# Softmax denominators of an attention sweep, inverted in a transposed layout

## The chip, the cores and the metric

The kernel runs on all 8 NeuronCores of one Trainium2 chip, with the same program on each core. The time is the device time in microseconds (us) of the slowest core. Each core takes one half (2048 tokens) of one of the four sequences; nothing passes between cores.

## The reference

One layer of a hybrid encoder on `x` of 4 x 4096 x 1024 in f32:

```
z = rms_norm(h) @ w_in;  q, k, v, xr, xg = split(z)
q, k = per-head rms_norm, 2-D rotary           # 8 query heads, 2 key/value heads of 64
pr = softmax(q k^T / 8);  y_attn = pr v         # bidirectional, all 4096 keys
y_lru = bidirectional_rglru(conv(xr)) * gelu(xg)
h = h + concat(rms_norm(y_attn), rms_norm(y_lru)) @ w_out
h = h + square(relu(rms_norm(h) @ w_up)) @ w_down
h = h + sigmoid(rms_norm(h) @ w_gate) * (p @ w_proj)
return rms_norm(h)
```

The softmax is taken with a fixed bound instead of a row maximum, so its denominator is a plain sum of exponentials over the 4096 keys; the output is the sum of exponentials times v, divided by that sum.

## The kernel before, in words

It is written by hand for five engines, each with its own instruction stream; every wait is a semaphore count. Three parts follow each other on a core: the input projection (keys and values for all 4096 tokens, queries for 2048), the recurrent head group (24 gates with scans), and the sweep with the tails.

**The sweep.** There are 16 units `u`: 4 query blocks of 512 queries (`qb`) times 4 groups `g` of two heads. A unit goes over the keys in 16 slots, two key tiles of 128 each, so the sweep has 256 slots `m` (`PAIRS`), and unit u ends with slot 16u + 15. In a slot TensorE computes the scores of the slot after (`qk`, into PSUM banks 0 to 3) and the products of this slot (`pv`): 8 matmuls with v into bank 4, and 4 with a block of ones into bank 5, which sum the exponentials. ScalarE takes two exponentials of 128 x 1024 in a slot (`exp`), into four buffers `PT`.

Bank 5 then holds the denominators: partitions 0 to 31 (all 32 rows the same) have head 0 summed over the even key tiles, 32 to 63 head 1, 64 to 95 head 0 over the odd tiles and 96 to 127 head 1, with the 512 queries along the columns.

**The end of a unit.** ScalarE copies bank 4 to `y0` and counts `s_ua`. VectorE copies the upper half of bank 5 to `dn`, adds the lower half to it (`sums_out`) and counts `s_ud` twice. The next unit's first matmuls into bank 4 wait for `s_ua`, those into bank 5 for `s_ud` (in `pv`). VectorE then runs `recip`: four reciprocals of 64 x 128 in place, two of them behind the tail units of the unit's first slot and two behind those of the second, and after the last of them four products of 32 x 512 on `y0`, which count `s_y0`. GpSimd squares `y0` (`y_sq`) in slot 16u + 18, for the norm over the four groups (`assq`).

**The tails.** All that follows the sweep for a block of 512 tokens (four blocks `tb`) is cut into units: `assq` (the norm of the attention output), `out`, `up`, `down`, `pgate`, `proj`, and `hssq` (norms), written here as out(tb, d) and so on. `WINDOWS` lays them over slots: for each list of units with their costs in us (`COST`, `gap`), the first and last slot; a unit lands in the slot that its running sum of costs gives (`SLOTS`). tail_units(0) takes slots 67 to 130, tail_units(1) 131 to 194, the first part of the third 195 to 255, and the rest with the fourth runs after the sweep (`LAST`). Blocks 1 and 2 begin with `assq` among the last `pgate` and `proj` units of the block before. The first window, slots 20 to 51, holds the four units `lssq` (slots 20, 28, 36 and 44): the norm of the recurrent output. For these GpSimd squares four tiles of `YLF` into `ylq`, TensorE sums them with ones, ScalarE takes the root as Ln and Exp (`rlt`), and VectorE scales (`GX`).

All engines walk the slots in the same order, each in order: an instruction that waits holds up everything behind it on its engine. Within the sweep the units' results alternate between banks 6 and 7, so a unit's first matmul waits until the unit before the last has been taken out of its bank. The results of `out`, `up`, `down`, `pgate` and `proj` are taken out by VectorE, those of the norms by ScalarE. In the first slot of a unit (m a multiple of 16) TensorE runs the tail units ahead of `pv`, in the others behind it. GpSimd runs, for the tails, the squares of relu (`AT`), and per unit of `out`, `down` and `proj` a square and a sum for the next norm (`sqn`, `sumh`).

Of the kernel before, what the change touches and what calls it, by code (L numbers as in the profile page):

```python
# [5 lines left out]
F32 = mybir.dt.float32  # L6
BF16 = mybir.dt.bfloat16
ALU = mybir.AluOpType
# [139 lines left out]
CUT = THIRD.index(("down", 2, 5, 0))  # L148
WINDOWS = [([("lssq", tb_) for tb_ in range(4)], 20, 52), (tail_units(0), 67, 131), (tail_units(1), 131, 195), (THIRD[:CUT], 195, 256)]

# [56 lines left out]
def build_program():  # L207
# [122 lines left out]
    rr = [G.take(f"rr{i}", 512, F32) for i in range(2)]  # L330
    rr_a = T(nc, "rra", 512, F32, END - 2048 - 64)
    rl = [G.take(f"rl{i}", 512, F32) for i in range(2)]
    gz = [G.take(f"gz{i}", 512, F32) for i in range(2)]
# [6 lines left out]
    def PS(bank, off, dims, p0=0, np_=128):  # L340
        st = psf.ap[0][0]
        return bass.AP(psf.tensor, psf.offset + p0 * st + bank * 512 + off, [[st, np_]] + [list(d) for d in dims])
# [60 lines left out]
    with nc.Block() as block:  # L403
# [70 lines left out]
        def _(e):  # L474
# [115 lines left out]
            def y_sq(u):  # L590

                if u >= 4:
                    e.wait_ge(s_fp, USE["assq", u // 4 - 1] + 1)
                e.wait_ge(s_y0, u + 1)
                square(ysq[u % 4].full(), y0[u % 4].full()).then_inc(s_ysq, 1)
# [65 lines left out]
            for m in range(PAIRS + 3):  # L661
                if m >= 18 and (m - 18) % 16 == 0:
                    y_sq((m - 18) // 16)
                for u in SLOTS[m] if m < PAIRS else []:
                    if u[0] in todo:
                        todo[u[0]](*u[1:])
# [6 lines left out]
        def _(e):  # L673
# [111 lines left out]
            def pv(n):  # L785
# [12 lines left out]
                if kt == 0 and u >= 1:  # L798

                    e.wait_ge(s_ud, 2 * u)  # L800
                for k in range(2):
# [485 lines left out]
        def _(e):  # L1287
            q = Count(q_dve)

            def tt(out, in0, in1, op):  # L1290
                return e.tensor_tensor(out=out, in0=in0, in1=in1, op=op)  # L1291
# [218 lines left out]

            def sums_out(u):

                e.wait_ge(s_pv, 16 * u + 16)
                e.tensor_copy(out=dn[u % 2].c(0, 512, p0=64, np_=64), in_=PS(5, 0, [[1, 512]], p0=64, np_=64)).then_inc(s_ud, 1)
                e.wait_ge(s_ud, 2 * u + 1)
                tt(dn[u % 2].c(0, 512, np_=64), PS(5, 0, [[1, 512]], np_=64), dn[u % 2].c(0, 512, p0=64, np_=64), ALU.add).then_inc(s_ud, 1)

            def recip(u, k):
                if k == 0:
                    e.wait_ge(s_ua, u + 1)  # L1520
                    e.wait_ge(s_ud, 2 * u + 2)
                d_ = dn[u % 2]
                q.on(e.reciprocal(out=d_.c(k * 128, (k + 1) * 128, np_=64), in_=d_.c(k * 128, (k + 1) * 128, np_=64)))  # L1523
                if k == 3:

                    e.wait_ge(q.sem, q.n)
                    for i in range(4):
                        y_ = y0[u % 4].c(0, 512, p0=32 * i, np_=32)
                        i_ = tt(y_, y_, d_.c(0, 512, p0=32 * (i // 2), np_=32), ALU.mult)
                    i_.then_inc(s_y0, 1)  # L1530

# [86 lines left out]
            for m in range(PAIRS + 2):  # L1618
                if m and m % 16 == 0:
                    sums_out(m // 16 - 1)  # L1620
                for u in SLOTS[m] if m < PAIRS else []:
                    if u[0] in todo:
                        todo[u[0]](*u[1:])
                if m >= 16 and m % 16 < 2:
                    recip(m // 16 - 1, 2 * (m % 16))
                    recip(m // 16 - 1, 2 * (m % 16) + 1)
            for u in LAST:
# [146 lines left out]
```

## Time and profile before

Median of three runs 1433.24 us (1432.54 to 1434.91). The profiled execution took 1431.43 us, with a span of 1429.9 us on its slowest core, core 0.

| engine | busy us | share of the span |
|---|---|---|
| TensorE (PE) | 1231.3 | 86% |
| ScalarE (ACT) | 908.1 | 64% |
| VectorE (DVE) | 679.9 | 48% |
| GpSimd (POOL) | 463.6 | 32% |

The spans of the eight cores lie between 1424.5 and 1429.9 us, the granted TensorE clock between 0.954 and 0.959. The sweep runs from 390 us to 1221 us. Up to 556 us it has almost no tails in it. Busy shares are means over stages that are bound by different engines; the chain of work that ended last, and the idle time in front of single instructions, tell which engine a stage waits for.

### The profile page before, as it was taken

The numbers are of one execution on the slowest core, as the hardware profiler recorded it, in microseconds if no ns is written. First come the engines' busy times: TensorE is split into PE (matmuls) and PEld (weight loads), VectorE is DVE, ScalarE is ACT, GpSimd is POOL, SyncE is SP. The second block draws the span as 40 slices with busy tenths as digits, with TensorE's granted clock in tenths as the row PEclk, the third lists the DMA queues.
The fourth block names the chain that finished last, engine by engine and source line by source line (L and its number), as shares of the span: only waits on it lengthen the run. The fifth ranks groups of instructions, "written<-read, shape, count | busy, mean of one in ns | idle before, by whom it ended". The sixth has DMA issues, their size and how long they took to land.

```text
span 1429.9 us, 35803 instructions; the slowest of 8 cores (1424.5 to 1429.9 us)
## 1 busy us (share of the span) xinstructions
PE 1231.3 (86%) x13688; PEld 519.1 (36%) x13688; DVE 679.9 (48%) x930; ACT 908.1 (64%) x1122; POOL 463.6 (32%) x461
## 2 busy tenths in 40 slices
PE   2799999656177778999998899999899999999995
PEld 1355554222022223344443344443333433444442
DVE  1578774788952223424225352331625422564216
ACT  4444567888999898656667765666787667230014
POOL 1456541112002203543123653222374321246314
PEclk9899999878599999999999999999999999999998
DMA  8623569999900060322221253423034242345431
GB/s 208 121 38 46 82 74 112 109 114 108 118 2 1 1 207 32 98 90 108 102 90 61 75 153 108 149 90 120 31 98 149 91 149 88 121 154 178 149 145 60
DMA packets 45235, 144.03 MB, mean 101 GB/s; under 512 B 13456, under 2 KB 22800, under 8 KB 34192
## 3 DMA queue, kind: packets, MB, share of 16 engines
q1 hardware_dynamic: 32480, 110.29, 22.5%
q0 software_dynamic: 12592, 31.46, 18.5%
q8 instruction: 115, 1.88, 0.5%
q14 instruction: 48, 0.39, 0.1%
HBM read 164.81 MB, written 29.36 MB: 136 GB/s over the span
## 4 chain that ended last, share of the span: by engine, by line
PE 68%; ACT 13%; DVE 8%; issue 7%; DMA 1%; POOL 1%; DVEq 0%; ACTq 0%; POOLq 0%
PE ps L675 67%; ACT PT L998 7%; ACT lr L998 2%; ACT L1005 1%; DMA xT<-xT 1%; ACT la L998 1%; DVE y L1291 1%; DVE dn L1523 1%; DVE gz L1291 1%; DVE HF L1476 1%; DVE gz L1297 1%; POOL ylq L482 1%; DVE H L1297 1%; DVE xc L1294 0%; ACT winq L998 0%
## 5 line engine op out<-in xcount | busy, mean ns | idle before, releaser
L998 ACT ACTIVATE PT<-ps,misc 128x1024 bf16<-128x1024 f32 x512 | 536.9, 1121 | 190.4 <-PE ps L675 190.3
L675 PE MATMUL ps<-hb,ring 128*32 128x512 bf16 (+1 forms) x3648 | 229.6, 383 | 6.5 <-DVE gz L1291 4.8
L675 PE MATMUL ps<-AT,ring 128*32 128x512 bf16 (+1 forms) x3040 | 233.1, 379 | 0.0
L675 PE MATMUL ps<-QT,KT 64*128 64x512 bf16 x1024 | 173.1, 392 | 64.4 <-ACT PT L998 59.0
L675 PE MATMUL ps<-PT,VX 128*32 128x512 bf16 x3072 | 218.6, 391 | 0.9 <-DVE dn L1291 0.9
L482 POOL TENSOR_TENSOR AT<-rl 128x512 bf16<-128x512 f32 x128 | 137.3, 1075 | 164.7 <-DVE rl L1294 164.1
L1294 DVE TENSOR_SCALAR rl<-ps 128x512 f32<-128x512 f32 x128 | 88.2, 691 | 183.0 <-PE ps L675 178.0
L1291 DVE TENSOR_TENSOR gz<-ps,rr 128x512 f32<-128x512 f32 x64 | 44.2, 690 | 258.0 <-PE ps L675 255.4
L675 PEld LDWEIGHTS ps<-AT,ring 128*32 128x32 bf16 (+1 forms) x3040 | 106.3, 97 | 114.6 <-issue 1.1
L675 PEld LDWEIGHTS ps<-hb,ring 128*32 128x32 bf16 (+1 forms) x3648 | 103.4, 98 | 115.4 <-issue 17.1
L675 PEld LDWEIGHTS ps<-QT,KT 64*128 64x128 bf16 x1024 | 38.8, 94 | 199.8 <-issue 198.7
L675 PEld LDWEIGHTS ps<-PT,VX 128*32 128x32 bf16 x3072 | 60.9, 96 | 125.2 <-issue 96.7
L675 PE MATMUL ps<-xT,winf 128*128 128x512 bf16 x384 | 94.5, 393 | 9.8 <-DVE winf L1294 5.3
L482 POOL TENSOR_TENSOR sqn<-H 128x512 f32<-128x512 f32 x49 | 50.9, 1039 | 144.7 <-DVE H L1291 116.5
L675 PE MATMUL ps<-XR,dg 128*128 128x512 bf16 x320 | 81.2, 407 | 10.6 <-ACT la L998 10.4
L482 POOL TENSOR_TENSOR ysq<-y 128x512 bf16<-128x512 f32 x16 | 17.6, 1101 | 222.6 <-DVE y L1291 222.6
L998 ACT ACTIVATE hbl<-H,prm 128x512 bf16<-128x512 f32 x16 | 11.4, 721 | 105.9 <-DVE H L1291 105.9
L675 PE MATMUL ps<-hbl,ring 128*128 128x512 bf16 x320 | 70.5, 379 | 0.1
L675 PE MATMUL ps<-xcb,wbd 128*128 128x512 bf16 x96 | 30.0, 412 | 45.3 <-ACT la L998 24.7
L577 POOL CAST xcb<-xc 128x1024 bf16<-128x1024 f32 x16 | 25.3, 1584 | 121.3 <-DVE xc L1294 105.7
L675 PE MATMUL ps<-winq,xT 128*128 128x256 bf16 (+1 forms) x384 | 62.0, 311 | 0.6 <-ACT winq L998 0.6
L615 POOL TENSOR_TENSOR sumh<-sumh,sqn 128x512 f32<-128x512 f32 x42 | 54.0, 1287 | 6.0
(135 smaller groups left out, 1495.8 us busy)
## 6 DMA issues: line engine op xcount, KB each, us to landing
ring<-wbf SPq DMA_DIRECT2D x80, 1024.0 KB, 4.8
wbf<-wst POOLq DMA_DIRECT2D x20, 1024.0 KB, 102.8
H<-xT SPq DMA_DIRECT2D x4, 2048.0 KB, 12.5
xT<-xT POOLq DMA_DIRECT2D x7, 1024.0 KB, 12.0
out<-H SPq DMA_DIRECT2D x24, 256.0 KB, 7.2
wsq<-w_in SPq DMA_DIRECT2D x8, 384.0 KB, 8.1
wsf<-w_in SPq DMA_DIRECT2D x8, 256.0 KB, 8.1
wsg<-w_in SPq DMA_DIRECT2D x8, 256.0 KB, 8.4
```

The costliest lines, as they stand in the source:

```text
L482: return e.tensor_tensor(out=out, in0=in_, in1=in_, op=ALU.mult)
L577: e.tensor_copy(out=xcb[n % 4].full(), in_=xc[n % 4].full()).then_inc(s_xcb, 1)
L615: q.on(e.tensor_tensor(out=sum_h.full(), in0=sum_h.full(), in1=sq_n[d % 2].full(), op=ALU.add))
L675: return e.matmul(out, lhsT=lhsT, rhs=rhs, start=start, stop=stop)
L998: return e.activation(out=out, in_=in_, func=func, **kw)
L1005: e.preload_act_table_set(TABLES[names[0]])
L1291: return e.tensor_tensor(out=out, in0=in0, in1=in1, op=op)
L1294: return e.tensor_scalar(out=out, in0=in0, scalar1=s1, scalar2=None, op0=op0)
L1297: return e.scalar_tensor_tensor(out=out, in0=in0, scalar=scalar, in1=in1, op0=op0, op1=op1)
L1476: e.tensor_tensor_scan(out=o_, data0=a_, data1=u_, initial=init, op0=ALU.mult, op1=ALU.add).then_inc(s_scan, 1)
L1523: q.on(e.reciprocal(out=d_.c(k * 128, (k + 1) * 128, np_=64), in_=d_.c(k * 128, (k + 1) * 128, np_=64)))
```

## The change

`sums_out` and `recip` become one function, `normalise`, which VectorE runs ahead of the tail units of a unit's following slot. It transposes bank 5 in blocks of 32 by 32 into `dn` (128 x 512, out of PSUM) and counts `s_ud`, once a unit now. Afterwards the 32 queries of a block lie on 32 partitions, and of each block of 32 equal columns one is needed: 16 columns in all. Four additions of 32 x 16 (every 32nd column of `dn`) sum even and odd key tiles into the new tile `ds`, one for each 32 partitions of the output; one reciprocal of 128 x 16 follows; a second transpose reads each of the 16 columns 32 times (stride 0) and writes `dn` with 128 x 512; and one product of 128 x 512 goes onto `y0`. There are three waits of VectorE for itself before the second transpose and the product, and the wait for `s_ua` stands before the product.

GpSimd's `y_sq` moves from slot 16u + 18 to 16u + 17, ahead of that slot's tail units. The three tail windows begin one slot sooner; the third keeps its end and has 62 slots for its units instead of 61. The place of the `lssq` units is not touched, nor is the order of the units.

```diff
-WINDOWS = [([("lssq", tb_) for tb_ in range(4)], 20, 52), (tail_units(0), 67, 131), (tail_units(1), 131, 195), (THIRD[:CUT], 195, 256)]
+WINDOWS = [([("lssq", tb_) for tb_ in range(4)], 20, 52), (tail_units(0), 66, 130), (tail_units(1), 130, 194), (THIRD[:CUT], 194, 256)]
...
+    ds = T(nc, "ds", 16, F32, END - 64)
...
-                if m >= 18 and (m - 18) % 16 == 0:
-                    y_sq((m - 18) // 16)
+                if m >= 17 and (m - 17) % 16 == 0:
+                    y_sq((m - 17) // 16)
...
-                    e.wait_ge(s_ud, 2 * u)
+                    e.wait_ge(s_ud, u)
...
-            def sums_out(u):
...
-            def recip(u, k):
...
+            def normalise(u):
+                d_ = dn[u % 2]
                 e.wait_ge(s_pv, 16 * u + 16)
+                e.transpose(out=d_.full(), in_=PS(5, 0, [[1, 512]])).then_inc(s_ud, 1)
+                e.wait_ge(s_ud, u + 1)
+                for i in range(4):
+                    lo = 32 * (i // 2)
+                    q.on(tt(ds.c(0, 16, p0=32 * i, np_=32), d_.v(0, [[32, 16]], p0=lo, np_=32),
+                            d_.v(0, [[32, 16]], p0=64 + lo, np_=32), ALU.add))
+                e.wait_ge(q.sem, q.n)
+                sync(e.reciprocal(out=ds.full(), in_=ds.full()))
+                sync(e.transpose(out=d_.v(0, [[32, 16], [1, 32]]), in_=ds.v(0, [[1, 16], [0, 32]])))
+                e.wait_ge(s_ua, u + 1)
+                tt(y0[u % 4].full(), y0[u % 4].full(), d_.full(), ALU.mult).then_inc(s_y0, 1)
...
                 if m and m % 16 == 0:
-                    sums_out(m // 16 - 1)
+                    normalise(m // 16 - 1)
                 for u in SLOTS[m] if m < PAIRS else []:
                     if u[0] in todo:
                         todo[u[0]](*u[1:])
-                if m >= 16 and m % 16 < 2:
-                    recip(m // 16 - 1, 2 * (m % 16))
-                    recip(m // 16 - 1, 2 * (m % 16) + 1)
```

## Rows read from the trace of the kernel before

**Rows 1.** The page: its first line, and the chain that ended last by engine.
```profile
span 1429.9 us, 35803 instructions; the slowest of 8 cores (1424.5 to 1429.9 us)
...
PE 68%; ACT 13%; DVE 8%; issue 7%; DMA 1%; POOL 1%; DVEq 0%; ACTq 0%; POOLq 0%
```

**Rows 2.** The chain in order of time, 420 to 440 us: start, length, work.
```profile
427.22 3.39 DVE dn L1523 x4
...
434.66 4.00 POOL ylq L482 x4
```

**Rows 3.** Timeline at the end of unit 0: start, us, instruction [idle before, releaser].
```profile
425.64 0.69 DVE L1514 COPY dn<-ps 64x512 f32<-64x512 f32 x1 [14.63 <-PE ps L675]
...
430.71 2.77 DVE L1291 TENSOR_TENSOR y<-y,dn 32x512 f32<-32x512 f32 x4
...
433.63 1.03 POOL L482 TENSOR_TENSOR ysq<-y 128x512 bf16<-128x512 f32 x1 [75.72 <-DVE y L1291]
...
435.73 0.83 PE L675 MATMUL ps<-PT,VX 128*32 128x512 bf16 x12
...
437.29 1.28 ACT L1005 ACT_TABLE_LOAD   x1
438.79 1.90 PE L675 MATMUL ps<-ylq,ones 128*32 128x512 bf16 x16 [2.23 <-POOL ylq L482]
...
440.80 0.60 ACT L998 ACTIVATE rlt<-ps 128x512 f32<-128x512 f32 x1 [2.22 <-PE ps L675]
```

**Rows 4.** Timeline at the end of unit 1.
```profile
466.13 0.69 DVE L1514 COPY dn<-ps 64x512 f32<-64x512 f32 x1 [3.46 <-PE ps L675]
...
476.23 0.83 PE L675 MATMUL ps<-PT,VX 128*32 128x512 bf16 x12
...
481.15 0.60 ACT L998 ACTIVATE rlt<-ps 128x512 f32<-128x512 f32 x1 [3.38 <-PE ps L675]
```

**Rows 5.** Groups by line and shape: count, busy us, mean ns, idle before.
```profile
L1514 DVE COPY dn<-ps 64x512 f32<-64x512 f32 x16 | 11.1, 695 | 48.1 <-PE ps L675 47.7
L1291 DVE TENSOR_TENSOR dn<-ps,dn 64x512 f32<-64x512 f32 x16 | 10.9, 683 | 1.7
L1523 DVE RECIPROCAL dn<-dn 64x128 f32<-64x128 f32 x64 | 55.0, 906 | 1.0
L1291 DVE TENSOR_TENSOR y<-y,dn 32x512 f32<-32x512 f32 x64 | 45.0, 703 | 2.3
L1294 DVE TENSOR_SCALAR misc<-prm 128x8 f32<-128x8 f32 x2 | 0.2, 168 | 8.6 <-DMA gq<-gqk 8.6
L1291 DVE TENSOR_TENSOR fgh<-fgh,rr 128x512 f32<-128x512 f32 x4 | 6.8, 1751 | 3.7 <-ACT rr L998 3.7
L615 POOL TENSOR_TENSOR sumh<-sumh,sqn 128x512 f32<-128x512 f32 x42 | 54.0, 1287 | 6.0
```

**Rows 6.** Timeline around unit 7's end (slots 128 to 132).
```profile
770.64 0.83 PE L675 MATMUL ps<-PT,VX 128*32 128x512 bf16 x12
...
774.10 0.83 PE L675 MATMUL ps<-PT,VX 128*32 128x512 bf16 x12
...
777.17 3.45 DVE L1291 TENSOR_TENSOR y<-y,dn 32x512 f32<-32x512 f32 x4
...
781.96 1.05 PE L675 MATMUL ps<-ysq,ones 128*32 128x512 bf16 x16 [3.57 <-DVE gz L1297]
...
790.31 3.49 PE L675 MATMUL ps<-hb,ring 128*32 128x512 bf16 x32 [3.56 <-DVE gz L1291]
```

**Rows 7.** Timeline around unit 11's end (slots 192 to 196).
```profile
1026.99 1.90 PE L675 MATMUL ps<-ysq,ones 128*32 128x512 bf16 x16 [3.63 <-DVE gz L1297]
...
1035.35 1.91 PE L675 MATMUL ps<-hb,ring 128*32 128x512 bf16 x32 [1.21 <-DVE gz L1291]
```

**Rows 8.** Waits of TensorE: in total us, times, longest.
```profile
PE ps L675 <- DVE rl L1294: 1.0, 2, 0.8
PE ps L675 <- DVE dn L1291: 0.9, 2, 0.5
```

**Rows 9.** Timeline in a slot without tail units (slot 19).
```profile
433.40 0.39 PE L675 MATMUL ps<-QT,KT 64*128 64x512 bf16 x2 [0.53 <-ACT PT L998]
```

More of the change, by code:

```diff
@@ L1508, in _ @@
                     tt(YLF[cc].c(lo, hi), YLF[cc].c(lo, hi), GX[cc].c(lo, hi), ALU.mult).then_inc(s_yg, 1)
-            def sums_out(u):
+            def normalise(u):
+                d_ = dn[u % 2]
                 e.wait_ge(s_pv, 16 * u + 16)
-                e.tensor_copy(out=dn[u % 2].c(0, 512, p0=64, np_=64), in_=PS(5, 0, [[1, 512]], p0=64, np_=64)).then_inc(s_ud, 1)
-                e.wait_ge(s_ud, 2 * u + 1)
-                tt(dn[u % 2].c(0, 512, np_=64), PS(5, 0, [[1, 512]], np_=64), dn[u % 2].c(0, 512, p0=64, np_=64), ALU.add).then_inc(s_ud, 1)
-            def recip(u, k):
[L1519 to L1530, printed above, removed]
+                e.transpose(out=d_.full(), in_=PS(5, 0, [[1, 512]])).then_inc(s_ud, 1)
[9 more added lines that the diff above has]
+                tt(y0[u % 4].full(), y0[u % 4].full(), d_.full(), ALU.mult).then_inc(s_y0, 1)
             def lssq(tb):
```

## The prediction

> **What bounds the kernel now.** I read the chain of waits first, since busy shares mix stages. It is TensorE for 68% of the span, ScalarE for 13%, VectorE for 8% [rows 1]. VectorE's 8% is what the change can touch, so I looked up where it lies. In the sweep VectorE's denominators are on the chain at two kinds of place.
>
> The first kind is in the stretch where the sweep has no tails (390 to 556 us). There ScalarE's exponentials set the pace: TensorE idles 0.53 us in a slot, waiting for them [rows 9]. Yet the chain runs through four reciprocals and then four squares `ylq` on GpSimd [rows 2]. The timeline says why: unit 0's denominators start at 425.64, y is done at 433.48, GpSimd's `y_sq` waits for that (idle 75.72 us) and the squares of `lssq` are queued behind it until 438.7; TensorE is ready for `lssq` at 436.56 and waits 2.23 us, and ScalarE, which is queued at the root of this sum, waits 2.22 us beyond its table load [rows 3]. With unit 1 it is the same, for 3.38 us [rows 4]. A GpSimd square that is needed only after unit 3 holds up one that is needed at once. Two places, and in a ScalarE-bound stretch ScalarE's idle time is lost.
>
> The second kind is at the ends of units 7 and 11, where `assq` stands among `pgate` and `proj` units, each of which asks VectorE for two operations of about 0.69 us. VectorE has unit work and the ten denominator operations at once: y is done at 780.62, TensorE idles 3.57 us before `assq`, then 3.56 us before a `pgate` (VectorE sits in `assq`'s scaling), and its next 32 matmuls take 3.49 us [rows 6] where the like take 1.91 us [rows 7]: those ran at the lower of the two clocks, 1.2 GHz. At unit 11 the stalls are 3.63 and 1.21 us, and the 16 `ysq` matmuls take 1.90 us instead of 1.05 [rows 6, 7]. Elsewhere in the tails TensorE is busy almost without gap, and all its waits for `rl` and `dn` together are 1.9 us [rows 8].
>
> **The new block's length.** Out go, per unit, a copy (0.695), an addition (0.683), four reciprocals (0.906) and four products (0.703) [rows 5]: 7.8 us of VectorE. In come eight operations. The product is a 512-column operation with two SBUF inputs like the old ones, 0.70: partitions beside each other cost nothing. The reciprocal of 16 columns: 0.17 for a very short operation plus 16 times 0.906/128, 0.28 [rows 5]. The four additions of 16 columns: 0.17 each, 0.7. The trace shows no transpose. From below it is bounded by the short operation, 0.17; from above by the longest 512-column operation of VectorE, 1.75 [rows 5]. I take 0.70, the row of the copy of 512 columns out of PSUM, which is nearest in size and operands. In sum 0.70 + 0.7 + 0.28 + 0.70 + 0.70 = 3.1 us, and five gaps of 0.1 us where VectorE waits for itself (the four products beginning at 430.71 end 7.84 us after the start, where their durations make 7.8 in all, so the gaps are small) [rows 3, 5]: 3.5 us from start to y, against 7.84. VectorE's busy time falls by 16 x 4.7 = 75 us, nearly all of it free time elsewhere. The first transpose frees bank 5 after 0.7 us, where copy and addition took 1.5.
>
> The Trainium skill, in VectorE: DVE Perf Modes, section The three transpose paths, gives 311 ns for a VectorE transpose of 128 x 128 in bf16. An estimate from it, four times that for 512 columns, is 1.24 us a transpose and 4.6 us for the block, and by it the sum below would come out at about 1423.7 us; no transpose of VectorE stands in the trace of before.
>
> **Part 1: `lssq` at units 0 and 1.** y after 3.5 us (429.1), `y_sq` 1.03, the four squares 4.0 [rows 2, 3], with semaphores 434.3; TensorE comes at 436.56, so 2.2 us are to spare. ScalarE's table load ends at 438.57, TensorE's 16 matmuls (1.05 us [rows 6]) by 437.7, so all 2.22 us of ScalarE's wait go [rows 3]. At unit 1: y at 469.6, squares done 474.9, TensorE ready at 477.06, its sum at 478.2, against 481.15 [rows 4]: 2.9 us. Together 5.1 us. What is late next is ScalarE itself. The squares of `lssq` 1 and 3 follow with their inputs long there.
>
> **Part 2: tails one slot sooner.** One slot that ran at ScalarE's pace is now one at TensorE's: TensorE's idle 0.53 us of it is saved [rows 9]. `assq` 0 in slot 66 needs unit 3's square, which comes some 4 us sooner, a slot being 2 us there: hidden. The weights and H are loaded behind `lssq`, tens of us ahead, and also start sooner: hidden. The third window's units are the same on one slot more, TensorE-bound: nothing. 0.5 us.
>
> **Part 3: unit ends 7 and 11.** Zero is the end of slot 127's `pv`. A slot with `pgate` and `proj` is 3.46 us of TensorE ([rows 6], 770.64 to 774.10): roughly 0.6 for scores, 0.65 products, 1.75 and 0.45 for the units. VectorE takes out slot 127's units (four times 0.69) until 3.9, then runs the block until 7.4. Bank 5 is free at 4.7, before TensorE asks (4.9): the old wait of 0.5 goes. Behind the block wait slot 128's `pgate` and `proj`; the former leaves its bank at 8.1, and TensorE wants that bank at 6.8: 1.4 us of a new stall. `proj` 3 is done at 9.6, GpSimd's square and sum of it (1.04 and 1.29 [rows 5]) at 12.1, and only behind them comes `y_sq`, at 13.1; TensorE is at `assq` at 11.6: 1.6 us. ScalarE has its table loaded sooner than before (it isn't held by a late `pgate`), the root is there at 16.1, the scaling takes VectorE till 18.9, the next `pgate` leaves its bank at 19.6 when TensorE wants it at 17.5: 2.1 us. With 0.8 before `out`, 5.9 us of stalls, against 0.5 + 3.57 + 3.56 + 0.8 = 8.4 and 1.6 us lost to the lower clock [rows 6]. At unit 11 again 5.9, against 5.8 (0.7 of small ones, 3.63, 1.21, 0.3) and 2.6 to the clock (0.85 at `ysq`, about 1.75 at the 32 matmuls behind it) [rows 7]. So 2.5 to 4.1 us and -0.1 to 2.5 us: which clock the shorter stalls leave I cannot tell, so the middle, 3.3 + 1.2 = 4.5 us. A block longer by 2.1 us (transposes of 1.75) would take some 4 us of this.
>
> **Part 4: other unit ends.** 1.9 us of waits for `rl` and `dn`, 0.5 of it counted above [rows 8]: 1.4 us. The longest span in which VectorE takes no tail unit out is 3.5 us, where it was up to 7.8; with two banks TensorE tolerates about one slot of 3 us there. I take 1.3 us.
>
> **Sum.** 5.1 + 0.5 + 4.5 + 1.3 = 11.4 us off the profiled execution's 1431.43: 1420.0. The median of the runs shown lies 1.8 us above that execution, so 1421.8 us is forecast. The other cores span down to 1424.5 [rows 1], so core 0's gain counts only while it stays slowest, but it starts at most 5.4 us above any other and the rest has parts 2 to 4 as well: the slowest stays within 1 us of this.
>
> **The rivals.** *Stalls rearranged*: parts 1 and 2 come, but at units 7 to 11 the block of 3.5 us in front of the units costs what it saves. For: my own count finds three new stalls of 1.4 to 2.1 us there; against: y is 4 us sooner. 11.4 - 4.5 = 6.9 us less, 1426.3. Chance 0.17. *Longer transposes, 1.2 to 1.75 us*: part 1 is untouched up to 2.2 us more, part 3 loses 2 to 4 us: 1423.7 to 1425.8. Chance 0.15; for it stands only that no row has one. *`lssq` held by something else*: GpSimd's squares sooner, but TensorE or ScalarE loses the time to a lower clock or a new order: 11.4 - 5.1, 1426.9; against it ScalarE's near gapless exponentials around. Chance 0.08. *Slower*: bank 5 is held by the first transpose. Now it is free 1.5 us after VectorE starts and TensorE waits 0.9 us for it in all [rows 5, 8], so there is little slack known beyond 1.5: each transpose of length T costs up to 15 (T - 1.5) us at the 15 unit ends, and from T = 1.8 part 1 shrinks too. It breaks even near T = 2.0; at 2.5 the stalls are 15 us, part 1 is down to 2.3, part 3 to about -3: 1431.43 + 15 - 2.3 + 3 - 1 = 1446, 1448 by the median. No row of VectorE with 512 columns is that long [rows 5]. Chance 0.05. *No change*: gains on core 0 are given back on the clock: 0.04. My forecast has 0.51.
>
> **How the numbers follow.** About 0.2% (2.9 us) is what this kernel's runs can tell from no change. Faster by more: 0.51 + 0.17 + 0.15 + 0.08 = 0.91; within: 0.04; slower 0.05. The range: downwards both clock losses gone (2.1 us) and shorter waits for `assq`, 1417; upwards past the rivals at 1426.9: 1428.
>
> **What would show it.** Right: `rlt` at units 0 and 1 with idle below 0.5 us before it; DVE busy near 605 us; y 3.5 us after `s_pv`; PE's idle before `ysq` down from 3.6 to under 2 us, and a new wait for `gz` of about 1.4 us in slot 129. Wrong: transposes above 1 us; new PE waits for `dn`; a lower clock in 390 to 556 us than before, or `ysq` still waited for by 3 us.

## The result and the profile after

Timed side by side, the kernel before took 1432.89 us (median of 4 runs, 1432.44 to 1434.91) and the changed one 1425.99 us (4 runs, 1425.08 to 1427.81): ratio 0.9947, 95% interval 0.9935 to 0.9960, or 6.9 us faster. Runs in which one die as a whole ran slower are left out of every median. 1421.8 us had been forecast, within 1417 to 1428. The sign and the range held; of the 11.4 us of the sum about 60% came. The profiled execution took 1426.44 us, the span of its slowest core is 1424.9 us.

The page's first line, the engines and the chain by engine, to be held against [rows 1]:

```profile
span 1424.9 us, 35742 instructions; the slowest of 8 cores (1418.9 to 1424.9 us)
...
PE 1228.1 (86%) x13643; PEld 520.5 (37%) x13688; DVE 613.5 (43%) x898; ACT 908.9 (64%) x1122; POOL 464.0 (33%) x461
...
PE 69%; ACT 13%; issue 7%; DVE 7%; DMA 2%; POOL 1%; DVEq 0%; ACTq 0%; SPq 0%; POOLq 0%
```

VectorE is busy 66 us less (679.9 before), where 75 had been forecast. The groups by line and shape of core 0 (count, busy us, mean ns, idle before) show that the additions kept 8 of the 9 us (19.2 instead of 11); they answer to the first four of [rows 5]:

```profile
L1292 DVE TENSOR_TENSOR ds<-dn 32x16 f32<-32x16 f32 x64 | 19.2, 300 | 3.2
L1523 DVE STREAM_TRANSPOSE dn<-ds 128x512 f32<-128x512 f32 x16 | 11.4, 712 | 1.7
L1515 DVE STREAM_TRANSPOSE dn<-ps 128x512 f32<-128x512 f32 x16 | 11.3, 709 | 50.3 <-PE ps L676 50.3
L1292 DVE TENSOR_TENSOR y<-y,dn 128x512 f32<-128x512 f32 x16 | 11.1, 693 | 2.8 <-DVE dn L1523 2.8
L1522 DVE RECIPROCAL ds<-ds 128x16 f32<-128x16 f32 x16 | 4.1, 253 | 1.6
```

Transposes, product and reciprocal are as forecast (0.70, 0.70, 0.28). The additions average 300 ns, not 170, and the mean hides two kinds. All 64 of them (minimum, median and maximum in ns):

```profile
L1292 DVE TENSOR_TENSOR ds<-dn x64: 172/181/1196, 425.6 to 1218.9; 32x16 f32<-32x16 f32 x64
```

The timeline at unit 0's end (start, us, instruction, [idle before, releaser]), the place of [rows 3], has the undisturbed block:

```profile
424.74 0.72 DVE L1515 STREAM_TRANSPOSE dn<-ps 128x512 f32<-128x512 f32 x1 [14.63 <-PE ps L676]
425.56 0.80 DVE L1292 TENSOR_TENSOR ds<-dn 32x16 f32<-32x16 f32 x4
426.47 0.25 DVE L1522 RECIPROCAL ds<-ds 128x16 f32<-128x16 f32 x1
426.82 0.71 DVE L1523 STREAM_TRANSPOSE dn<-ds 128x512 f32<-128x512 f32 x1
427.71 0.69 DVE L1292 TENSOR_TENSOR y<-y,dn 128x512 f32<-128x512 f32 x1 [0.17 <-DVE dn L1523]
428.55 1.04 POOL L483 TENSOR_TENSOR ysq<-y 128x512 bf16<-128x512 f32 x1 [71.53 <-DVE y L1292]
```

From 424.74 to 428.40 it is 3.66 us, where 3.5 had been forecast and 7.84 stood before. ScalarE's `rlt` of unit 1's end, which had waited 3.38 us [rows 4], is now:

```profile
476.04 0.60 ACT L999 ACTIVATE rlt<-ps 128x512 f32<-128x512 f32 x1 [0.32 <-PE ps L676]
```

At unit 7's end, the place of [rows 6], the block looks otherwise:

```profile
764.36 0.70 DVE L1515 STREAM_TRANSPOSE dn<-ps 128x512 f32<-128x512 f32 x1
764.58 1.04 POOL L483 TENSOR_TENSOR sqn<-H 128x512 f32<-128x512 f32 x1 [0.69 <-DVE H L1298]
765.16 2.12 DVE L1292 TENSOR_TENSOR ds<-dn 32x16 f32<-32x16 f32 x4
765.76 1.27 POOL L616 TENSOR_TENSOR sumh<-sumh,sqn 128x512 f32<-128x512 f32 x1
767.39 0.25 DVE L1522 RECIPROCAL ds<-ds 128x16 f32<-128x16 f32 x1
...
768.64 0.69 DVE L1292 TENSOR_TENSOR y<-y,dn 128x512 f32<-128x512 f32 x1 [0.17 <-DVE dn L1523]
...
770.08 1.91 PE L676 MATMUL ps<-hb,ring 128*32 128x512 bf16 x32 [2.21 <-DVE gz L1292]
...
775.52 1.90 PE L676 MATMUL ps<-ysq,ones 128*32 128x512 bf16 x16 [1.56 <-POOL ysq L483]
...
782.44 1.91 PE L676 MATMUL ps<-hb,ring 128*32 128x512 bf16 x32 [0.73 <-DVE gz L1292]
...
787.25 1.05 PE L676 MATMUL ps<-GX,ring 128*32 128x512 bf16 x16 [0.74 <-DVE gz L1298]
```

Four additions of 16 columns last 2.12 us there. Two of them are stretched. The first ends with GpSimd's square (`sqn<-H`, 764.58 to 765.62), the third with its sum (`sumh<-sumh,sqn`, 765.76 to 767.03); the second and the fourth, between and behind the two, are short. In narrow windows of the same timeline the two stretched ones stand alone:

```profile
765.16 0.49 DVE L1292 TENSOR_TENSOR ds<-dn 32x16 f32<-32x16 f32 x1
...
765.89 1.18 DVE L1292 TENSOR_TENSOR ds<-dn 32x16 f32<-32x16 f32 x1
```

The block is 4.97 us long, and the new stall in slot 129 is 2.21 us. It is so on every core, and not at unit 7 alone: 16 of a core's 64 additions are held. The block takes 3.66 us at units 0 to 3, 4.97 or 4.98 at units 6, 7, 10 and 11, where two additions are held, and 3.97 or 3.98 at the other eight, where one is.

**Where the gain lies.** Spans move by some us for reasons ahead of the sweep: over the eight cores the first exponential starts at 387.0 to 390.6 us before and at 388.1 to 392.8 after, on lines that the change doesn't touch. So I measure from it: the start of ScalarE's `y<-ps` at each unit's end, less the start of the first exponential, median of the eight cores of the profiled execution. For unit 2, core 0 of the changed kernel (500.50 less 389.71 is 110.8):

```profile
389.71 4.13 ACT L999 ACTIVATE PT<-ps,misc 128x1024 bf16<-128x1024 f32 x4
...
500.50 0.60 ACT L999 ACTIVATE y<-ps 128x512 f32<-128x512 f32 x1 [0.41 <-PE ps L676]
```

```
mark (us)                 unit 2    4      7      8      9     11     12     13     15   end of span
before                    115.3  200.9  373.5  442.6  502.8  617.0  680.6  731.4  830.0  1038.7
changed                   110.8  196.6  369.1  436.6  495.1  609.3  675.3  724.0  822.0  1031.2
c0 (the same, once more)  110.8  196.9  369.2  436.6  496.0  610.0  675.6  724.5  822.5  1031.7
e1_queue_only             110.8  194.7  367.4  435.4  495.7  610.5  673.6  725.0  823.6  1032.2
e2_block_only             111.1  195.1  368.0  437.2  496.9  611.0  671.1  722.0  820.0  1029.6
e3_third_window           111.1  197.4  369.9  437.1  495.6  610.0  671.7  722.5  820.6  1030.1
e4_one_input              110.8  196.9  369.2  435.0  493.1  606.8  669.8  718.4  816.5  1025.3
e5_square_16              110.8  196.6  369.2  437.9  496.9  610.4  676.0  724.9  822.9  1031.9
e6_longer_block           110.8  197.8  372.1  442.9  502.9  617.6  687.3  737.0  835.0  1043.7
e7_split_block            110.8  197.0  369.5  438.0  495.9  609.5  675.3  724.1  822.1  1031.3
e8_bank_held              110.8  196.2  371.4  439.2  498.5  613.0  680.4  729.7  829.5  1038.6
e9_two_transposes         111.1  195.2  367.8  434.5  493.6  608.0  670.8  721.5  820.2  1029.3
e10_one_input_old_windows 110.8  194.8  368.1  435.3  494.5  609.6  669.8  720.8  818.9  1027.8
e11_windows_only          111.1  199.4  371.7  442.4  500.6  614.5  683.0  731.7  830.3  1039.2
```

Two profiles of the changed kernel differ by up to 0.9 us in a mark and by 0.5 at unit 15. Single cores of one profile lie 3 to 7 us apart at unit 15, so medians nearer than 1 us are not told apart. In the profiled executions of c0 and e7 two cores began the sweep some 20 us late; their marks agree with the others', since they are counted from there.

Of the gain of 8.0 us at unit 15, 4.5 are there at unit 2; none comes up to unit 7 (4.4); from unit 7 to 9 come 3.3 (to 7.7); from 11 to 13, 0.3 is lost (7.7 to 7.4); 0.6 comes behind.

One caution for the marks between. The sooner windows put more tail work ahead of them: one `up` more at unit 4, a `pgate` and a `proj` at unit 7, one `up` at units 8, 9 and 12, a `pgate` and two `proj` at unit 11 (2.6 us by `COST`), by the lists that `SLOTS` gives. At units 2, 13 and 15 the lists are alike. So a kernel with new windows is compared with one with old windows only between those marks, and from 7 to 9, where both ends carry about the same surplus.

### The profile page after: what moved, and what is told of

Its sections match the earlier page's. It is cut to its first block, busy times and chain, and to the rows that moved or that the text cites. A ratio compares the mean times of both kernels' runs of the same rounds, so it can differ in the third digit from the quotient of the medians.

```text
span 1424.9 us, 35742 instructions; the slowest of 8 cores (1418.9 to 1424.9 us)
## 1 busy us (share of the span) xinstructions
PE 1228.1 (86%) x13643; PEld 520.5 (37%) x13688; DVE 613.5 (43%) x898; ACT 908.9 (64%) x1122; POOL 464.0 (33%) x461
## 4 chain that ended last, share of the span: by engine, by line
PE 69%; ACT 13%; issue 7%; DVE 7%; DMA 2%; POOL 1%; DVEq 0%; ACTq 0%; SPq 0%; POOLq 0%
PE ps L676 69%; ACT PT L999 7%; ACT lr L999 2%; ACT L1006 1%; ACT la L999 1%; DMA xT<-xT 1%; DMA tabS<-ropeS 1%; DVE HF L1477 1%; DVE gz L1298 1%; DVE xc L1295 0%; DVE gz L1292 0%; DVE li L1298 0%; DVE H L1298 0%; ACT li L999 0%; DVE fgh L1292 0%
## 5 line engine op out<-in xcount | busy, mean ns | idle before, releaser
L676 PEld LDWEIGHTS ps<-xT,winf 128*128 128x128 bf16 x384 | 37.5, 101 | 51.7 <-issue 17.5
```

Source lines behind the costliest of these rows:

```text
L676: return e.matmul(out, lhsT=lhsT, rhs=rhs, start=start, stop=stop)
```

## The experiments

Each edit is against the changed kernel unless it is said otherwise. Times are medians, compared on the same chip with the kernel before. The changed kernel once more: 1427.1 us, ratio 0.9968 [0.9931, 1.0004]. In most of these comparisons the interval is as wide as the effects, so the verdicts rest on the marks and on single lines.

> The changed kernel once more, beside the next three on the same chip. Both theories: 6 to 7.5 us under the kernel before (ratio 0.995 to 0.996). It gives the scale for the others and the spread of its own clock.

**1. Is it the queue of GpSimd, or VectorE's block?** e1 is the kernel before, with `y_sq` of units 0 to 2 alone moved behind the `lssq` squares.

```diff
-                if m >= 18 and (m - 18) % 16 == 0:
+                if m >= 18 and (m - 18) % 16 == 0 and m > 60:
                     y_sq((m - 18) // 16)
+                if m in (22, 38, 54):
+                    y_sq((m - 22) // 16)
```

> The kernel before, with one edit: GpSimd's square of y0 for units 0 to 2 stands at slot 16u + 22, behind the squares of lssq, instead of 16u + 18. VectorE's work is untouched. Theory A (the order on GpSimd's queue is what cost time at units 0 and 1): 4.5 to 5 us under the kernel before, ScalarE's idle time before rlt under 0.5 us at both places, unit 2 ending some 110.8 us after the first exponential instead of 115. Theory B (the length of VectorE's denominators as such is on the path there): no change, 0 us.

Measured: 1427.2 us, ratio 0.9971 [0.9935, 1.0007]. Unit 2's mark is 110.8, as with the whole change; unit 15's 823.6. So part 1 needed no shorter denominators: VectorE does what it did before (681.3 us busy), and only GpSimd's order was in the way. This one edit has 6.4 of the change's 8.0 us at unit 15; 1.9 of them come behind unit 2, where e1 moves nothing but unit 2's own square, and no run shows why.

**2. The block without the new slots.** e2 has the new block, with windows 67, 131 and 195 and `y_sq` in slot 18, as before; e3 puts only the third window back.

```diff
-(tail_units(0), 66, 130), (tail_units(1), 130, 194), (THIRD[:CUT], 194, 256)]
+(tail_units(0), 67, 131), (tail_units(1), 131, 195), (THIRD[:CUT], 195, 256)]     # e2
+(tail_units(0), 66, 130), (tail_units(1), 130, 194), (THIRD[:CUT], 195, 256)]     # e3
...
-                if m >= 17 and (m - 17) % 16 == 0:     # e2 alone
+                if m >= 18 and (m - 18) % 16 == 0:
```

> Only VectorE's part of the change: the transposed block in place of sums_out and recip; the windows and the place of GpSimd's square as before. Theory A (slot shift worth little, the third window's new dealing costs 1 to 2 us): 5.5 to 8 us under the kernel before, so as fast as the whole change or faster by up to 1 us. Theory B (the shifts bring a good part of what came behind unit 2): 4.5 to 5 us under the kernel before.

> The changed kernel with the third tail window at slots 195 to 255 as before; the first two stay one slot sooner. Theory A (the new dealing put hssq(1, 2) behind an out in one slot, and TensorE waits 2.2 us for the exponentials behind the root): that wait is replaced by one of about 0.7 and 0.5 us, 0.5 to 1.5 us under the changed kernel. Theory B (that wait is absorbed by what follows): equal within 0.5 us or slower by the slot.

Measured: e2 1423.8 us, ratio 0.9932 [0.9891, 0.9973], unit 15 at 820.0; e3 1425.0 us, 0.9937 [0.9910, 0.9965], at 820.6. Both beat the whole change (822.0 and 822.5) by the marks. The third window is the larger part of it (1.4 to 1.9 us; the two windows before it 0.6, which the marks don't tell from nothing): on one slot more its running sum of costs deals hssq(1, 2) into slot 200, behind out(2, 3), where it had stood at the head of slot 201. TensorE then meets its scores late, on all eight cores. Its timeline in the changed kernel, and at the same place in e3, core 0 each:

```profile
1046.77 0.39 PE L676 MATMUL ps<-QT,KT 64*128 64x512 bf16 x2 [2.23 <-ACT PT L999]
```

```profile
1045.95 1.05 PE L676 MATMUL ps<-GX,ring 128*32 128x512 bf16 x16 [0.72 <-ACT rr L999]
1048.68 0.39 PE L676 MATMUL ps<-QT,KT 64*128 64x512 bf16 x2 [0.50 <-ACT PT L999]
```

**3. Are the additions held?** e4 replaces each addition by a reduce of one input over a like-sized view, so the odd key tiles' sums are missing from the denominators.

```diff
-                    q.on(tt(ds.c(0, 16, p0=32 * i, np_=32), d_.v(0, [[32, 16]], p0=lo, np_=32),
-                            d_.v(0, [[32, 16]], p0=64 + lo, np_=32), ALU.add))
+                    q.on(e.tensor_reduce(out=ds.c(0, 16, p0=32 * i, np_=32), in_=d_.v(0, [[32, 16], [1, 2]], p0=lo, np_=32), axis=AX.X, op=ALU.add))
```

> The changed kernel with each of the four additions replaced by a reduction over two equal columns of the even tiles' sums, with one SBUF input; the odd tiles' sums are left out, so the output is another. Theory A (an addition with two SBUF inputs is held while GpSimd runs one with two inputs): the four take about 0.8 us at units 7 and 11 as elsewhere, instead of 2.1, the block there 3.7 us instead of 5.0, the stall in slot 129 near 0.9 us instead of 2.2, in all 2 to 3 us under the changed kernel. Theory B (the additions are slow there for another reason, such as the waits around them): 2.1 us again, no gain.

Measured: 1421.6 us, ratio 0.9905 [0.9872, 0.9937]; unit 15 at 816.5, 5.5 us ahead of the changed kernel, which is more than expected. The stall in slot 129 is 0.87 us instead of 2.21. At unit 7's end:

```profile
764.48 0.80 DVE L1519 TENSOR_REDUCE ds<-dn 32x16 f32<-32x32 f32 x4
765.08 1.28 POOL L616 TENSOR_TENSOR sumh<-sumh,sqn 128x512 f32<-128x512 f32 x1
...
768.07 1.91 PE L676 MATMUL ps<-hb,ring 128*32 128x512 bf16 x32 [0.87 <-DVE gz L1292]
```

A reduce is another operation than an addition, so e4 alone doesn't show that it is the second input that matters. The trace of the kernel before does. Its four products at unit 7's end, with two inputs from SBUF each, take 3.45 us [rows 6], where those at unit 0's take 2.77 [rows 3]; GpSimd's sum runs into the first of them. And two groups of VectorE on `H`, one that reads a PSUM bank and `H` and one that reads `gz` and `H`, both from SBUF, differ in their longest (core 0; minimum, median and maximum in ns). 26 of the 32 instructions of the first group run beside one of GpSimd, and none is longer than 0.693 us; 5 of the second do, and each of these takes 0.989 us or more:

```profile
776.73 1.27 POOL L615 TENSOR_TENSOR sumh<-sumh,sqn 128x512 f32<-128x512 f32 x1
...
L1291 DVE TENSOR_TENSOR H<-ps,H x32: 673/692/693, 557.9 to 1277.5; 128x512 f32<-128x512 f32 x32
...
L1297 DVE SCALAR_TENSOR_TENSOR H<-gz,H x32: 691/693/1591, 764.8 to 1415.3; 128x512 f32<-128x512 f32 x32
```

**4. Which length matters, and where?** e6 runs the second transpose three times over (1.65 us at the block's end); e8 runs the first one three times before bank 5 is given free; e5 puts `y_sq` in slot 16; e7 puts all but the first transpose behind the slot's tail units.

```diff
+                for _ in range(2):          # e6, ahead of the wait for s_ua
+                    sync(e.transpose(out=d_.v(0, [[32, 16], [1, 32]]), in_=ds.v(0, [[1, 16], [0, 32]])))
...
+                for _ in range(2):          # e8, ahead of the one that counts s_ud
+                    sync(e.transpose(out=d_.full(), in_=PS(5, 0, [[1, 512]])))
...
-                if m >= 17 and (m - 17) % 16 == 0:     # e5
+                if m >= 16 and m % 16 == 0:
...
                 if m and m % 16 == 0:                  # e7: of normalise only the first transpose
+                    free_bank(m // 16 - 1)
...
+                if m and m % 16 == 0:                  # and the rest behind the slot's units
+                    normalise(m // 16 - 1)
```

> The changed kernel with the second transpose run three times: the block is 1.7 us longer at all 16 unit ends, bank 5 is freed as before. Theory A (the block's length counts only at units 7 and 11, and at 0 and 1 there are 2 us to spare): 2.5 to 4.5 us over the changed kernel. Theory B (it counts at every unit end in the tails): 12 times 1.7 us, 15 to 20 us over. Theory C (VectorE's time is free everywhere): 0.

> The changed kernel with the first transpose done three times over before bank 5 is given free: free after about 2.3 us instead of 0.75, the block 1.55 us longer, which tests the forecast's slower rival. Theory A (only the block's length counts): as the run with two more transposes at the block's end, less the ratio of the lengths: 12.9 x 1.55 / 1.65 = 12 us, unit 15 at 834, TensorE's waits on dn below 2 us in all. Theory B (the slower rival: every unit end loses what the bank is held beyond 1.5 us): another 15 x 0.8 = 12 us of waits on dn, unit 15 at 846, about 1450 us, and unit 3 already 2 us late.

> The changed kernel with GpSimd's square one slot sooner still, at 16u + 16, ahead of the first slot's tail work. Theory A (at units 7 and 11 the square stands behind a square and a sum of proj, 2.3 us, that come later than y): the wait of 1.6 us before ysq's matmuls goes at both, 1 to 3 us under the changed kernel. Theory B (GpSimd, now waiting for y with sqn queued behind it, delays what feeds the next norm, and TensorE waits elsewhere): no gain, within 0.7 us.

> The changed kernel with the block cut in two: the first transpose, which frees bank 5, stays at the slot's beginning; the additions and all behind them come after the slot's tail units. Units 0 to 2 have no tail units there, so nothing changes before 535 us. Theory A (the stall of 2.2 to 3.2 us in slots 129 and 193 comes from the block standing in front of the tail units, and y is not what the square waits for): those stalls fall below 0.5 us, the wait for ysq stays under 2 us, 2 to 5 us under the changed kernel. Theory B (time at these unit ends is only moved between stalls): within 1 us of the changed kernel.

Measured: e6 1438.2 us, ratio 1.0071 [1.0024, 1.0117], unit 15 13.0 us behind the changed kernel. That is neither theory, nearer to the dearer. Nothing is lost to unit 2, 1.2 us up to unit 4, 3.3 between units 7 and 8, 3.7 between 11 and 12, and about 1 to 1.5 at the ends of units 4, 5, 8, 9 and 12. There a block of 3.98 us costs no more than e4's 3.65, within 0.5 us by the marks, and one of 5.61 does. At the ends of units 6, 10, 13 and 14 even the longer block (6.62 us at the first two) costs nothing. So length alone doesn't decide; what stands in the slots beside it does too.

e8, with a block 1.6 us longer too, costs only 7.5 us at unit 15 (829.5, 1.0007 [0.9998, 1.0016]); it too is neither theory. The third transpose gives the bank free so late that GpSimd's sum is nearly over when the additions begin, and they escape the hold. Core 1 at unit 7's end:

```profile
765.74 1.27 POOL L616 TENSOR_TENSOR sumh<-sumh,sqn 128x512 f32<-128x512 f32 x1
...
765.96 0.72 DVE L1517 STREAM_TRANSPOSE dn<-ps 128x512 f32<-128x512 f32 x1
...
766.78 0.89 DVE L1292 TENSOR_TENSOR ds<-dn 32x16 f32<-32x16 f32 x4
```

12 us expected for the length less the 5.5 of e4 is 6.5, and the waits for the bank would come on top; this sum fits, but no run separates its terms. The waits are real but small, by the view of TensorE's waits on core 0 (total us, times, longest), where the slower rival wanted 12 us:

```profile
PE ps L676 <- DVE dn L1517: 5.1, 7, 1.7
```

e5 took 1427.7 us (0.9966 [0.9937, 0.9995], unit 15 at 822.9) and e7 1428.1 us (0.9969 [0.9923, 1.0014], 822.1): no gain. In each the wait only moved. In e5 the one before `ysq` is gone, and the one before the next `pgate` is 3.48 us (core 0, as for e7 below):

```profile
765.62 1.91 PE L676 MATMUL ps<-hb,ring 128*32 128x512 bf16 x32 [2.20 <-DVE gz L1292]
777.31 3.00 PE L676 MATMUL ps<-hb,ring 128*32 128x512 bf16 x32 [3.48 <-DVE gz L1292]
```

In e7 the wait in slot 129 is gone, and those before `ysq` and the next `pgate` are 2.38 and 3.56 us:

```profile
790.46 1.05 PE L676 MATMUL ps<-ysq,ones 128*32 128x512 bf16 x16 [2.38 <-DVE gz L1298]
798.69 1.66 PE L676 MATMUL ps<-hb,ring 128*32 128x512 bf16 x16 [3.56 <-DVE gz L1292]
```

**5. A whole version without the hold, and the windows again.** e9 stands on e2 and takes bank 5 out by two transposes of 64 rows, the halves side by side on the same partitions, so that one-input reduces give the full sums. e10 is e2 with e4's reduces (odd tiles left out). e11 is e1 (old block) with the new windows.

```diff
-                e.transpose(out=d_.full(), in_=PS(5, 0, [[1, 512]])).then_inc(s_ud, 1)
+                e.wait_ge(s_y0, u)
+                sync(e.transpose(out=dnn.c(512, 1024, np_=64), in_=PS(5, 0, [[1, 512]], p0=64, np_=64)))
+                e.transpose(out=dnn.c(0, 512, np_=64), in_=PS(5, 0, [[1, 512]], np_=64)).then_inc(s_ud, 1)
...
+                    q.on(e.tensor_reduce(out=ds.c(0, 16, p0=32 * i, np_=32), in_=dnn.v(0, [[32, 16], [512, 2]], p0=lo, np_=32), axis=AX.X, op=ALU.add))
```

> The block of run e2 (windows 67, 131, 195 and y_sq in slot 18 as before), but bank 5 is taken out by two transposes of 64 rows, the upper half's beside the lower half's on the same partitions, so that the four additions become reduces of one input each (pairs 512 columns apart). Bank 5 is then free after about 1.5 us instead of 0.75. Numbers are the start of ScalarE's copy y of a unit, counted from the first exponential, median of the cores; before has 830.0 at unit 15, e2 has 820.0. Theory A (length at every unit end and the hold by GpSimd both cost): a 64-row transpose lasts as long as one of 128 rows, 0.71 us, so the block is 4.4 us at every end against 3.66 in isolation and 4.97 at units 7 and 11; the slope of the run with two more transposes (12.9 us for 1.65) makes the added 0.75 cost about 5.5, and the hold's end gives 5.9 back: 819.5 to 821, about 1424 us. Theory B (only the ends of units 7 and 11, where GpSimd runs its two-input sum, are tight): the other ends swallow 0.75 us, units 7 and 11 gain: unit 15 at 815 to 817, about 1420 us. Either way no addition is longer than 0.3 us, and TensorE's wait on dn appears again, below 0.3 us each.

> Run e2 (new block, windows 67, 131, 195, y_sq in slot 18) with run e4's reduces of one input in place of the additions; the odd tiles' sums are left out of the denominators. Theory A (the hold of the additions and the place of the windows are two independent costs): both come off, 5.7 and 2.1 us at unit 15: 822.1 - 7.8 = 814.3, about 1419.5 us; the pgate wait in slot 129 below 1.6 us, that of unit 11 below 1.5. Theory B (both buy the same slack): about as e4, 816 to 817, 1421.5 us.

> Run e1 (old block; y_sq of units 0 to 2 four slots later) with the changed kernel's windows 66, 130, 194. With e1 (old block, old windows: 823.6 at unit 15), e2 (new, old: 820.0) and the changed kernel (new, new: 822.1 and 822.4) it makes a table of two by two. Theory A (the new dealing costs by itself, whatever the block, mainly by the first unit of the third window that out(2,3) pushes back): 825.4 to 826.2 at unit 15, 1.8 to 2.6 us over e1, of it about 1.6 behind unit 11. Theory B (the sooner tails need the shorter block, because they meet the old 7.8 us one): 827.5 or more, the surplus at units 8 and 12. Theory C (the windows cost nothing; y_sq in slot 17 costs it): 823.3 to 824.2.

Measured: e9 1425.0 us, ratio 0.9942 [0.9929, 0.9955], unit 15 at 820.2: theory A's number (819.5 to 821). A transpose of 64 rows is no shorter, and the reduces lie wholly inside GpSimd's sum without being held. Core 1 at unit 7's end:

```profile
759.39 0.72 DVE L1517 STREAM_TRANSPOSE dnn<-ps 64x512 f32<-64x512 f32 x1
760.21 0.71 DVE L1518 STREAM_TRANSPOSE dnn<-ps 64x512 f32<-64x512 f32 x1
...
760.69 1.26 POOL L617 TENSOR_TENSOR sumh<-sumh,sqn 128x512 f32<-128x512 f32 x1
...
761.02 0.89 DVE L1522 TENSOR_REDUCE ds<-dnn 32x16 f32<-32x32 f32 x4
```

One expectation of it missed: TensorE's waits for `dnn` are up to 0.64 us, not 0.3. What the hold's end gives, the second transpose takes.

e10 came out at 1422.4 us, ratio 0.9919 [0.9906, 0.9931], unit 15 at 818.9: neither theory. On e2 the reduces give 1.1 us, where on the changed kernel they gave 5.5. Most of the difference lies at unit 11: from its mark to unit 12's the reduces give 3.0 us on the changed kernel (66.0 to 63.0) and nothing on e2 (60.1 to 60.2), because e2's additions aren't held there. GpSimd is done before they begin, on all eight cores; core 0 of e2:

```profile
1004.04 1.04 POOL L483 TENSOR_TENSOR sumh<-H 128x512 f32<-128x512 f32 x1 [8.98 <-DVE H L1298]
...
1005.48 0.81 DVE L1292 TENSOR_TENSOR ds<-dn 32x16 f32<-32x16 f32 x4
```

Theory A had taken for granted that both stretched groups, units 7's and 11's, stand in e2 as well.

e11 came out as theory B said: 1433.8 us, 1.0000 [0.9990, 1.0009], unit 15 at 830.3, 6.7 us behind e1. 4.7 of it are there at unit 4 already, where theory B had put it at units 8 and 12; about 2 of these are the `up` more that is done by then (e3 against e2: 2.3), the rest goes with a wait for `ysq` of 1.5 to 2.3 us behind unit 3's end, where `assq` now stands in slot 66. At the ends of units 7 and 11 e11 has `assq` in the slot in which the old block only finishes y (775.84 on core 1), and TensorE waits longer there than anywhere in the sweep of any other run, by its timeline on core 1:

```profile
777.17 1.90 PE L677 MATMUL ps<-ysq,ones 128*32 128x512 bf16 x16 [7.02 <-POOL ysq L482]
```

Together (unit 15's mark):

```
                              old windows      new windows     new less old
old block, 7.8 us             823.6 (e1)       830.3 (e11)     +6.7
new block, additions          820.0 (e2)       822.0, 822.5    +2.0 to +2.5
new, one-input reduces        818.9 (e10)      816.5 (e4)      -2.4
```

The price of the sooner windows falls with the length of the block at unit ends 7 and 11. In the middle row part of that price is the hold itself: with the old windows two additions are held at unit 7 and none at unit 11, with the new ones two at each. The sign of the last line is not settled: single cores lie at 815.9 to 820.8 in e10 and at 814.6 to 820.4 in e4, and the intervals of the ratios overlap.

The table also shows the block alone, with the windows held fixed, stretch by stretch. On the old windows (e1 to e2) it gives -0.3 us from unit 2 to 7, -0.6 from 7 to 9, 0.7 from 9 to 11, 3.5 from 11 to 13 and 0.6 behind; on the new ones (e11 to the changed kernel, whose square stands in slot 17 too) 2.3, 2.9, -0.3, 2.5 and 0.6.

## Why the forecast was right in sign and too large in size

**The block's length: right but for one term.** 3.66 us against 3.5. The rival of longer transposes fell: 0.71 and 0.71 us. The sum that took 1.24 us for each, an estimate from the Trainium skill (VectorE: DVE Perf Modes, The three transpose paths), gave 1423.7 us. That time came nearer than mine, but by luck: the transposes took 0.71 us and not 1.24, and the measurement decides. The term mis-sized is the additions: 0.7 us in the forecast, 0.80 at unit 0, but 2.12 at unit 7. I priced them by an operation with one input and asked of no row what GpSimd does at that moment, though the forecast itself had its square and sum of `proj` in the same slots.

The trace shows the stretched additions ending with GpSimd's square and sum; e4 and e9 show that VectorE operations of the same size with one input aren't held; and the rows already in hand had the sign of it, 3.45 us for four products at unit 7 [rows 6] against 2.77 at unit 0 [rows 3]. The Trainium skill (GPSIMD Engine Reference, Specifications) says that GpSimd shares its SBUF interfaces with VectorE, with contention from VectorE instructions "with two SBUF inputs". These traces agree, and give the price: up to 1.20 us for an addition of 0.18.

**Part 1: right.** 5.1 us forecast for units 0 and 1. 4.5 at unit 2's mark on the median; `rlt` waits 0.32 us and less. e1 confirms the mechanism. The 5.1 were core 0's: on three cores of the kernel before `rlt` waited only 0.4 us at unit 0, where core 0 waited 2.22.

**Part 2: the step that failed, at its third window.** "TensorE-bound: nothing" was wrong: a window with another number of slots deals its units anew, and hssq(1, 2) fell behind out(2, 3). From unit 11 to 13 the whole change takes 114.7 us and e3, with the third window alone put back and the same units ahead and between, 112.5: 2.2 us. At unit 15 it is 1.4 to 1.9 us, and all the new slots together cost 2.0 to 2.5, where the forecast had a gain of 0.5. A part of this goes with the hold at unit 11's end, which the old windows don't have: without held additions (e4 against e10) no such cost is seen.

**Part 3: there, but not as it was added up.** 4.5 us forecast, 3.3 at unit 7 and 1.2 at unit 11. In the changed kernel 3.3 came at unit 7 (from 7 to 9). At unit 11, 0.3 was lost from 11 to 13, although the changed kernel had 2.6 us less of units left to do there by `COST`. The block alone gives 2.9 and 2.5 us on the new windows, and -0.6 and 3.5 on the old ones (5.4 and 2.9 in sum). So the block is worth about what the forecast said at these two places, but how much at which of them depends on the windows. The stalls of unit 7 on core 0, forecast and measured: slot 129 1.4 and 2.21, `ysq` 1.6 and 1.56, the next `pgate` 2.1 and 0.73 (1.73 on cores 1, 3 and 6), `out` 0.8 and 0.74; 5.9 and 5.24 in sum. The held additions made the first longer, and the third was shorter by about as much. At unit 11 the forecast had the same stalls as at unit 7; the first is 3.17 us there, on every core. The clock it had called unknown. At unit 11 of the slowest core, 4, the timeline shows its worse end:

```profile
1011.84 3.57 PE L676 MATMUL ps<-hb,ring 128*32 128x512 bf16 x32 [3.17 <-DVE gz L1292]
...
1025.18 3.37 PE L676 MATMUL ps<-hb,ring 128*32 128x512 bf16 x32 [3.56 <-DVE gz L1292]
```

Behind each stall the 32 matmuls last 3.4 to 3.6 us instead of 1.91: the lower of the two clocks. Cores 0, 2, 3 and 6 have 1.73 us for the second stall and take 65.0 us from unit 11 to 12, cores 1, 4 and 5 have 3.56 and take 68.0. With the reduces (e4) the way from unit 11 to 12 takes 63.0 us instead of 66.0, so the hold cost something there that a block of the forecast's length would not have had.

**Part 4: about as forecast for the block, hidden in the whole change.** 1.3 us forecast. The waits for `dn` and `rl` are gone from TensorE's list on core 0, where they were 1.9 us [rows 8]. The marks of the whole change gain only 0.5 us outside of the places above, but from unit 2 to 7 the changed kernel does a `pgate` and a `proj` more in the same time. The block alone, on the old windows, gives 1.0 us at these ends (-0.3, 0.7 and 0.6).

**The account of the 11.4 us.** The marks give 8.0 at unit 15. With the windows left as they were (e2) it is 10.0, where parts 1, 3 and 4 had 10.9: 4.2 at unit 2, for 5.1, and 5.8 behind it, for 5.8. So of the 3.4 that are missing part 2 is 2.5 to 3.0 (a loss of 2.0 to 2.5 for a gain of 0.5), and part 1 most of the rest. The 5.8 met exactly are luck in part: 1.9 of them come in e1 too, whose block is the old one, and the block's 3.9 lie elsewhere than forecast. The hold is not a term of its own: its removal gives 5.5 us with the new windows and 1.1 with the old ones. That the changed kernel without it (e4, 1421.6 us) meets the 1421.8 forecast is therefore partly chance, as the third window stands in it unmended. The medians have 6.9 us instead of 8.0: 0.5 us is lost again from unit 15 to the end of the span (7.5 there), and the sweep began later in the changed kernel's profiled run, as above.

**The rivals.** "Stalls rearranged" had 1426.3 and is nearest in time, but it isn't what happened: it wanted part 3 at zero and part 2 whole. "`lssq` held by something else" and "longer transposes" fell. The slower rival's place is real, as e8 shows, at less than half its price (5.1 us of waits for 12), and a transpose of 0.71 us never reaches it.

**Open.** Why e1 gains 1.9 us behind unit 2, and why e10, which is 2.4 us ahead of e2 at unit 9, is only 1.4 ahead at unit 11, was not found. Among the tails, additions with two inputs escape the hold only at e2's unit 11 and, behind a longer first transpose, in e8; no version lets them escape at unit 7 by order. Of the versions with the full sum, e2 (0.9932), e3 (0.9937) and e9 (0.9942) have the lowest ratios; all three beat the kernel before, and only by the marks, not by the intervals, the change.

## What to carry to other kernels

Before you credit an engine's work with a wait, read what is queued at the waiting place: moving one GpSimd square that nobody needed yet gave most of what a rewritten block of VectorE gave (6.4 of 8.0 us). Price a short operation with what its neighbour does at that moment, and not by its length in isolation: the smallest operations of this block were the ones that stretched, six times over, and two rows of the same four products, 2.77 and 3.45 us, had told of it. And when a window of planned work gets another length, list where each unit lands anew; "the same units on one slot more" is not the same order. A mark inside such windows compares kernels only where the same units lie ahead of it.

## What was not expected of the hardware

- A VectorE addition of 32 x 16 with two SBUF inputs takes 0.172 to 0.181 us, and up to 1.20 us while GpSimd adds two tiles of 128 x 512 (1.27 us). While GpSimd squares a tile (1.04 us) it is held too, 0.49 us in the row above. A reduce of one input, 0.173 to 0.203 us, stays as it is, and so does an addition of 128 x 512 with one input in PSUM (0.693 at the longest).
- A VectorE transpose of 512 columns of f32 takes 0.71 us, whether out of PSUM or reading each of 16 columns 32 times with stride 0, and with 64 rows as with 128.
- The reciprocal of fewer columns is shorter: 0.906 us for 64 x 128, 0.253 us for 128 x 16.
